# A routed expert stage: block counts in packed words, TensorE's expert loops written out, another queue for the table's store

## What was changed

- The running sums of four experts, 6 bits each, are packed into one integer word, eight words in all, made on VectorE with one multiplication and one reduction. `items_d` and its computation go.
- TensorE's outer loop over pairs and the inner `value_load`s go: the 32 experts are written out in a row, each with a loop over its own number of blocks, counted from zero; the bounds are unpacked from the words by shift and mask in registers. A word is read two experts ahead of its use. The wait for the down weights is worked out from the written-out expert number.
- SyncE reads all eight words once, after the second half of the second expert's gate and up loads, and unpacks its bounds from them.
- The table is stored from ScalarE's queue, after `exp_logits(1)`, and no longer from SyncE's behind the waits for the `x1` stores. It is one DMA, so `s_its` counts to 16.
- GpSimd waits for the `x1` stores after the first three gathers, no longer ahead of clearing `xrow`.
- VectorE reads the number of blocks after it has cleared `hb` and `orow`.

The diff without the declarations of the tiles:

```diff
@@ -42,6 +42,7 @@
 FT = FE // P
 BLK = 64
 EG = E // G
+PACK, SHIFT = 4, 6
 MAX_ITEMS = 2 * SEQ // BLK + E - 1
 NI = MAX_ITEMS + 3
 NONE = 8192
@@ -83,8 +84,7 @@
     modg_d = scratch("modg_d", (P, D // 2))
     x1_d = scratch("x1_d", (SEQ, D))
     h2_d = scratch("h2_d", (SEQ, D))
-    items_d = scratch("items_d", (P, 1), I32)
-    nitems_d = scratch("nitems_d", (1, 3 + E), I32)
+    nitems_d = scratch("nitems_d", (1, 2 + E // 4), I32)
 
     top = ExitStack()
     sems = {}
@@ -1518,17 +1518,13 @@
             def last_item(eng):
                 return eng.value_load(nitems_d[0:1, 0:1], min_val=E - 1, max_val=MAX_ITEMS - 1)
 
-            def turn(eng, i):
-
-                return eng.value_load(items_d[ds(i, 1), 0:1], min_val=1, max_val=E)
-
-            def blocks_before(eng, o):
-
-                return eng.value_load(nitems_d[0:1, ds(2 + o, 1)], min_val=0, max_val=MAX_ITEMS)
-
-            def blocks_through(eng, o):
-
-                return eng.value_load(nitems_d[0:1, ds(3 + o, 1)], min_val=1, max_val=MAX_ITEMS)
+            def packed_word(eng, w):
+
+                return eng.value_load(nitems_d[0:1, 2 + w:3 + w], min_val=0, max_val=(1 << SHIFT * PACK) - 1)
+
+            def blocks_through(words, o):
+
+                return (words[o // PACK] >> (SHIFT * (o % PACK))) & ((1 << SHIFT) - 1)
 
             with nc.Block() as block:
                 def transposes(pe, j, q):
@@ -1642,17 +1638,15 @@
                         sp.wait_ge(s_x1[j], 16)
                     for m in range(4):
                         load_gate_up(sp, 1, m)
-                    sp.wait_ge(s_tab, 1)
-                    sp.dma_start(items_d[:, :], itab[:]).then_inc(s_its, 16)
-                    sp.dma_start(nitems_d[:, :], nit[0:1, :]).then_inc(s_its, 16)
-                    sp.wait_ge(s_its, 32)
-                    n = last_item(sp)
                     sp.wait_ge(s_ids, 1)
                     sp.wait_ge(s_g2, 1)
                     for m in range(4, 8):
                         load_gate_up(sp, 1, m)
+                    sp.wait_ge(s_its, 16)
+                    n = last_item(sp)
+                    words = [packed_word(sp, w) for w in range(E // PACK)]
                     for o in range(1, E):
-                        through = blocks_through(sp, o - 1)
+                        through = blocks_through(words, o - 1)
                         if o + 1 < E:
                             for m in range(8):
                                 if m % 2 == 0:
@@ -1661,7 +1655,7 @@
                         for t in range(FT):
                             sp.wait_ge(s_dt[t], through + 1)
                             load_down(sp, o, t)
-                    sp.wait_ge(s_guq[3], blocks_through(sp, E - 2))
+                    sp.wait_ge(s_guq[3], blocks_through(words, E - 2))
                     sp.dma_start(frow[:], bcast(final_norm_w, D)).then_inc(s_fr, 16)
                     sp.wait_ge(s_os, 16 * n + 16)
                     for j in range(TT):
@@ -1701,7 +1695,7 @@
                         pool.dma_start(h2_d[j * P:(j + 1) * P, :], rows[:, 1, :]).then_inc(s_h2p, 16)
                     pool.wait_ge(s_wou, PIECES - CT)
                     pool.iota(i128[:], [[1, P]], base=0, channel_multiplier=0).then_inc(s_io, 1)
-                    pool.iota(ip[:], [[0, 1]], base=-1, channel_multiplier=1).then_inc(s_io, 1)
+                    pool.iota(ip[:], [[0, 1]], base=0, channel_multiplier=1).then_inc(s_io, 1)
                     pool.iota(iid[:], [[P, TT], [0, 2]], base=1, channel_multiplier=1).then_inc(s_io, 1)
                     pool.wait_ge(s_h2p, 16 * HT)
                     for j in range(HT, TT):
@@ -1709,14 +1703,12 @@
                         pool.dma_start(h2_d[j * P:(j + 1) * P, :], h2_tile(j), accum_op=ALU.add).then_inc(s_h2s[j], 16)
                     for j in range(HT, TT):
                         x1_store(j)
-                    for j in range(TT):
-                        pool.wait_ge(s_x1[j], 16)
                     pool.wait_ge(s_res, 8 * HT)
                     pool.memset(xrow[:], 0.0).then_inc(s_xz, 1)
 
                     pool.wait_ge(s_gp, 32)
                     pool.dma_start(gp[0:1, :], b_mod[:, 5 * D:6 * D], accum_op=ALU.add).then_inc(s_gb, 16)
-                    pool.wait_ge(s_its, 32)
+                    pool.wait_ge(s_its, 16)
                     def gather(i, col):
 
                         pool.tensor_copy(tix[:], col).then_inc(s_tix, 1)
@@ -1747,6 +1739,8 @@
                     pool.wait_ge(s_xt2, 4)
                     gather(2, gix[:, 2:3])
                     n = last_item(pool)
+                    for j in range(TT):
+                        pool.wait_ge(s_x1[j], 16)
                     with pool.Fori(0, n) as i:
                         pool.wait_ge(s_xt2, 2 * i + 6)
                         gather(i + 3, gix[:, ds(i + 3, 1)])
@@ -1819,8 +1813,9 @@
                         last = pe.matmul(ps[:, 1024:1024 + 2 * NI], hot[:, a, :], val[:, a, :, :].rearrange("p v n -> p (v n)"),
                                          start=(a == 0), stop=(a == 2 * TT - 1))
                     last.then_inc(s_ids, 1)
-                    pe.wait_ge(s_its, 32)
+                    pe.wait_ge(s_its, 16)
                     n_items = last_item(pe)
+                    words = [packed_word(pe, 0)]
                     pe.wait_ge(s_gb, 16)
                     pe.wait_ge(s_gws, 1)
                     pe.wait_ge(s_ls, 2)
@@ -1833,28 +1828,30 @@
                     pe.wait_ge(s_xr2, 16)
                     transpose_rows(pe)
 
-                    def block_of(j, par, v):
-                        gate_up(pe, j, par, v)
+                    def block_of(j, o, b):
+                        gate_up(pe, j, o % 2, o + 1)
                         transpose_hidden(pe)
                         pe.wait_ge(s_xr2, 16 * j + 32)
                         transpose_rows(pe)
-                        w = turn(pe, j)
                         pe.wait_ge(s_hT, j + 1)
                         pe.wait_ge(s_or, j + 1)
-                        down(pe, w)
-
-                    with pe.Fori(0, E // 2) as a:
-                        for par in range(2):
-                            with pe.Fori(blocks_before(pe, 2 * a + par), blocks_through(pe, 2 * a + par)) as j:
-                                block_of(j, par, 2 * a + par + 1)
-                    w = turn(pe, n_items + 1)
+                        down(pe, 1 if o == 0 else o + ((b + MAX_ITEMS) >> SHIFT))
+
+                    begin = 0
+                    for o in range(E):
+                        if o % PACK == PACK - 2 and o + 2 < E:
+                            words.append(packed_word(pe, o // PACK + 1))
+                        end = blocks_through(words, o)
+                        with pe.Fori(0, end - begin) as b:
+                            block_of(begin + b, o, b)
+                        begin = end
                     pe.wait_ge(s_g2, 2)
                     pe.wait_ge(s_hb, n_items + 2)
                     pe.transpose(ps[:, BANK_G2:BANK_G2 + P], ident[:], ident[:])
                     transpose_hidden(pe)
                     pe.wait_ge(s_hT, n_items + 2)
                     pe.wait_ge(s_or, n_items + 2)
-                    down(pe, w)
+                    down(pe, E)
 
                 @block.scalar
                 def _(act):
@@ -1950,7 +1947,9 @@
                     evacuate(TT - 1, 3)
                     std(1)
                     exp_logits(1)
-                    act.wait_ge(s_its, 32)
+                    act.wait_ge(s_tab, 1)
+                    act.dma_start(nitems_d[:, :], nit[0:1, :]).then_inc(s_its, 16)
+                    act.wait_ge(s_its, 16)
                     n_items = last_item(act)
                     act.wait_ge(s_g2, 1)
                     act.activation(g2row[:], ps[:, BANK_G2:BANK_G2 + HALF_ROW], ACT.Copy).then_inc(s_g2, 1)
@@ -2165,13 +2164,14 @@
                     dve.wait_ge(s_res, 8 * HT)
                     dve.wait_ge(s_io, 3)
                     order(dve.memset(nit[:, 1:2], 2 * SEQ - 1))
-                    order(dve.memset(nit[:, 2:3], 0))
+                    for a in range(PACK):
+                        order(dve.memset(pw[:, a:a + 1], float(1 << SHIFT * a)))
                     order(dve.tensor_copy(f128[:], i128[:]))
                     order(dve.tensor_copy(fid[:], iid[:]))
                     order(dve.tensor_copy(pf[:], ip[:]))
                     ts(i64[:], i128[:], BLK - 1, None, ALU.bitwise_and)
                     order(dve.tensor_copy(f64[:], i64[:]))
-                    ts(pside[:], pf[:], float(BLK) - 1.5, None, ALU.is_gt)
+                    ts(pside[:], pf[:], float(BLK) - 0.5, None, ALU.is_gt)
                     ts(wE[:], f128[:, 0:E], -1.0, float(E), ALU.mult, ALU.add)
                     ts(w8[:], f128[:, 0:G], -1.0, float(G), ALU.mult, ALU.add)
                     ts(thr[:], f128[:, 0:SEQ // BLK], float(BLK), None, ALU.mult)
@@ -2268,21 +2268,15 @@
 
```

(23 more changed lines are left out.)

## The computation

```python
def hybrid_layer(x, c_act, ...):
    ...
    x = x + g1[:, None, :] * mix                     # mix: conv and SSD groups, out projection
    h = modulate(rms_norm(x, norm2_w), sh2, sc2).reshape(bsz * seq, d)
    idx, gw = grouped_route(h, w_router, router_bias)    # 2 experts of 32 per token, with weights
    y = routed_experts(h, idx, gw, w_gate, w_up, w_down).reshape(bsz, seq, d)
    return x + g2[:, None, :] * y

def routed_experts(h2d, idx, gw, w_gate, w_up, w_down):
    ...                                              # assignments sorted by expert, in padded blocks
    def expert_block(args):
        xb, e = args
        hb = jax.nn.silu(xb @ w_gate[e]) * (xb @ w_up[e])
        return hb @ w_down[e]
    ...
    return jnp.zeros((t, d), h2d.dtype).at[tok_sorted].add(contrib)
```

## Baseline

| what | value |
|---|---|
| median of 3 runs | 3192.32 us |
| the profiled execution's own time | 3175.82 us |
| its span | 3174.0 us |
| TensorE matmul busy | 2638.9 us (83% of the span) |
| VectorE, ScalarE, GpSimd busy | 1323.8, 613.6, 293.8 us |
| gate and up matmuls L1571 | 3136 records, 746.3 us busy, 637 ns each |
| down matmuls L1582 | 1600 records, 368.5 us busy, 615 ns each |
| TensorE granted clock, 1860 to 2060 us | 0.91 of full speed |
| DMA in the same stretch | 0.71 of 16 engines, 267 GB/s |
| HBM read, written | 662.28 MB, 74.01 MB |
| chain that ended last: TensorE, DMA, issue | 46%, 8%, 6% |

### Its profile

How to read it: one execution, slowest core, us unless ns; L and a number is a source line. 1 busy time by engine, 2 the same in 40 slices (tenths; PEclk the granted TensorE clock), 3 DMA queues, 4 the chain that set the end, 5 groups by cost and what they waited for, 6 DMA issues and landing times.

```text
span 3174.0 us, 31116 instructions
## 1 busy us (share of the span) xinstructions
PE 2638.9 (83%) x11851; PEld 1598.4 (50%) x11851; DVE 1323.8 (42%) x1435; ACT 613.6 (19%) x869; POOL 293.8 (9%) x507
## 2 busy tenths in 40 slices
PE   2799999999997779999828787776987779896883
PEld 2577777777686567888713232222322223332331
DVE  5879999987575765444331111110110101111113
ACT  5322222212125633232300000000000000000002
POOL 0000000001111101000000111110110101110110
PEclk8899999999997999999859898898988889998987
DMA  9733333336675445564486767779469985798646
GB/s 330 252 103 100 106 99 99 105 94 211 193 225 188 129 175 184 152 237 171 165 282 275 304 269 286 295 297 367 148 216 375 369 311 195 287 411 353 260 178 259
DMA packets 238484, 718.42 MB, mean 226 GB/s; under 512 B 26256, under 2 KB 120608, under 8 KB 180684
## 3 DMA queue, kind: packets, MB, share of 16 engines
q1 hardware_dynamic: 190098, 552.38, 45.8%
q0 software_dynamic: 37744, 130.08, 14.1%
q10 hardware_dynamic: 10570, 35.05, 2.9%
HBM read 662.28 MB, written 74.01 MB: 232 GB/s over the span
## 4 chain that ended last, share of the span: by engine, by line
PE 46%; DMA 8%; issue 6%; DVE 2%; SPq 1%; ACT 0%; POOL 0%; POOLq 0%; ACTq 0%; DVEq 0%
PE ps L1571 22%; PE ps L1582 11%; PE ps L1771 3%; PE ps L1773 3%; PE ps L1772 3%; DMA ring<-in_w_up_dram 2%; DMA ring<-in_w_gate_dram 2%; PE ps L1590 2%; DMA wraw_o<-in_w_out_dram 1%; DMA x_d<-xb 1%; PE ps L1548 1%; PE ps L1598 1%; SPq L1531 1%; DMA x1f<-x_d 1%; DMA nitems_d<-nit 1%
## 5 line engine op out<-in xcount | busy, mean ns | idle before, releaser
L1571 PE MATMUL ps<-ring,xT 128*64 128x512 f32 x3136 | 746.3, 637 | 242.9 <-issue 149.5
L1571 PEld LDWEIGHTS ps<-ring,xT 128*64 128x64 f32 x3136 | 255.2, 147 | 730.4 <-issue 714.5
L2300 DVE COPY hidT<-ps 128x256 f32<-128x256 f32 x50 | 21.2, 424 | 956.6 <-PE ps L1598 956.6
L1582 PE MATMUL ps<-dring,hidT 128*64 128x512 f32 x1600 | 368.5, 615 | 35.4 <-issue 26.0
L715 PE MATMUL ps<-hh,wih 128*128 128x512 f32 x1056 | 337.0, 400 | 6.2 <-DVE wil L703 6.2
L715 PE MATMUL ps<-hl,wih 128*128 128x512 f32 x1056 | 330.5, 394 | 0.0
L715 PE MATMUL ps<-hh,wil 128*128 128x512 f32 x1056 | 329.9, 393 | 0.0
L1049 DVE SCALAR_TENSOR_TENSOR acc<-u,vcur,acc 128x1024 f32<-128x1024 f32 x240 | 308.3, 1284 | 8.0
L1960 ACT ACTIVATE gsl<-ps 64x512 f32<-64x512 f32 x49 | 29.1, 593 | 1365.0 <-PE ps L1571 1365.0
L1582 PEld LDWEIGHTS ps<-dring,hidT 128*64 128x64 f32 x1600 | 115.1, 141 | 252.1 <-issue 238.7
L715 PEld LDWEIGHTS ps<-hh,wih 128*128 128x128 f32 x1056 | 198.6, 189 | 59.4 <-issue 8.0
(11 more groups left out here) (361 smaller groups left out, 2946.6 us busy)
## 6 DMA issues: line engine op xcount, KB each, us to landing
ring<-in_w_gate_dram SPq DMA_DIRECT2D x128, 1024.0 KB, 13.7
ring<-in_w_up_dram SPq DMA_DIRECT2D x128, 1024.0 KB, 15.8
dring<-in_w_down_dram SPq DMA_DIRECT2D x128, 1024.0 KB, 7.5
wm<-in_w_mod_dram POOLq DMA_DIRECT2D x88, 512.0 KB, 4.2
wraw_i<-in_w_in_dram SPq DMA_DIRECT2D x72, 512.0 KB, 4.9
wraw_o<-in_w_out_dram SPq DMA_DIRECT2D x128, 256.0 KB, 3.4
wmA<-in_w_mod_dram SPq DMA_DIRECT2D x54, 512.0 KB, 5.4
u<-in_w_mod_dram POOLq DMA_DIRECT2D x24, 512.0 KB, 4.7
```

Of the source, the lines that this page charges most:

```text
L1571: last = pe.matmul(ps[rows_, BANK_GU:BANK_GU + FE], xT[:, t, h, :], ring[:, gu_slot(par, 2 * q + kind), FE * k:FE * k + FE], start=(q + k ...
L1582: last = pe.matmul(ps[BLK * half:BLK * half + BLK, BANK_D + 512 * n:BANK_D + 512 * n + 512], hidT[:, t, :], dring[:, t, c0:c0 + 512], star ...
```

## Measured

The kernel after takes 2914.69 us (median of 4 runs, 2911.51 to 2919.73); the kernel before took 3194.88 us beside it (4 runs).

The account below looks back on a forecast made before the run. The expert stage sets the end, limited by TensorE for experts with several blocks and by weight loads for successive one-block experts. 30 + 125 + 15 + 10 - 40 = 140 us off 3192 gives 3050 us, between 2990 and 3125.

Parts of the forecast that it names:

- The start: From complete table to first expert matmul: storing from ScalarE's queue and less TensorE issue start the first expert some 30 us earlier.
- The gaps of issue: TensorE's idle on issue before gate/up (138 us) and down matmuls (22.8 us): written out, about 125 us fall away.
- 40 us given back to weight loads: Expert stage: a TensorE that arrives earlier meets weight loads more often, so 40 us of the gain is lost.
- 15 us from matmuls at a lowered clock behind a gap: TensorE in the expert loops: some 15 us more saved from matmuls no longer running at a lowered clock after a gap.
- 10 us from SyncE's reads of the bounds: SyncE's reads of the bounds, ahead of loads in the chain: removing them returns about 10 us.
- Gaps of about 4 us inside a pair of experts and 10 us where the pair loop goes back: TensorE's expert boundaries: gaps alternate, about 4 us within a pair, about 10 us at the outer loop; written out, 1 to 1.5 each.
- The rival: TensorE's 31 expert transitions: fetching code not just run costs about 15 x 6 us more, ending near 3255 us; slower: 0.05.

## Looking back

### Why the prediction was wrong

The direction and the place were right, and the size was half of what was measured, 140 us against 280. The main cause of the measured gain: TensorE read the two bounds of each expert's block loop from DRAM at addresses made in a register, two dependent loads each, four per expert. These held it for up to 12.7 us where weight loads had just been issued. With the loops already written out, giving these reads fixed addresses took the kernel from 3176.4 to 2966.1 us, 210 of the 280 us.

- **The start, forecast at 30 us: 30 us in the traces, partly by luck.** I took the 16.4 us of the table's store for the weight loads ahead of it and expected some 6 us on ScalarE's queue. With the store moved and both tables kept it took 17.1 us there; the way from the complete table to the first expert matmul shrank from 46.4 us to 37.1 only, and the kernel went from 3198.1 to 3179.2 us. The second table, 128 rows of 4 bytes, was the slow one; without it the store took 4.42 us and the way 16.7 us. The prediction did not price dropping that table.
- **The gaps of issue, forecast at 125 us: the pool was mis-sized, and this is the step that failed.** The prediction took 138 us ahead of the gate and up matmuls and 22.8 us ahead of the down matmuls as idle on issue, of which 125 us would go, and a further 79.8 us as held by the gate weights, as the profile lays it. They were the same thing. At a boundary like the one at 1815.0 us the bound reads ended at 1814.2 us, and the load that the profile names was of the expert after the one that waited; all the waits laid to the gate weights, and one of 12.7 us laid to the up weights, ended 0.8 to 0.9 us after a read. When the addresses of the reads were made fixed, the waits laid to the gate weights fell from 102.6 to 0.6 us with every weight load in place. So reads, of the bounds and ahead of the down matmuls of the turn, account for about 256 us of TensorE's idle time in the expert stage (138 + 26 + 79.8 + 12.7; the 22.8 us are 26 over the whole stage), of which 7 are left: 249 us won, not 125.
- **40 us given back to weight loads, which a TensorE that arrives earlier meets more often: the mechanism is right, the size was 76 us.** Real waits for weights went from 9 us (101.7 laid to them, less 92.5 that were reads) to 85.6. The prediction subtracted 40 us from a pool that lacked 92.
- **15 us from matmuls at a lowered clock behind a gap: 53 us.** TensorE's busy time in the stage fell from 1194.4 to 1141.8 us for the same 5329 instructions. Behind a gap of 9.9 us the 64 gate and up matmuls of a block took 15.8 us and behind none 13.7; behind the gap that ends at 1815.0 us the granted clock was 0.50 in the first 4 us (1.2 of 2.4 GHz) and 0.97 in the next 12. Over the stage it rose from 0.90 to 0.97. With 31 boundaries and further gaps ahead of the down product some 2 us for each would have been nearer.
- **10 us from SyncE's reads of the bounds: not seen.** With SyncE reading each bound by itself again the kernel took 2919.7 us against 2914.7 us, with overlapping intervals.
- **The sum.** In the two traces 249 + 53 - 76 makes 226 us against 225.2 in the expert stage; with 30 at the start and 6 that arose ahead of the block table, the two traces differ by 261 us. The medians differ by 280: the execution that was profiled of the kernel before is faster (3175.8 us) than all its others, and the kernel before varies more from run to run (3182 to 3209 us) than the kernel after.
- **Gaps of about 4 us inside a pair of experts and 10 us where the pair loop goes back: wrong.** The branch back took 0.22 us and lay in a gap of 4 us, not in one of 10. At 17 boundaries twelve weight loads were issued in the gap or just ahead of it, and the gaps are 6.7 to 12.7 us; at the ten where none was they are 2.3 to 4.6 us. With a quarter of the bytes in each load the pointer loads had medians of 1.7 and 1.1 us instead of 4.3 and 3.0.
- **The rival, slower because each written-out expert has to be fetched: it did not occur.** With the loops written out and the reads kept the stage fetched 31 instruction packets of 16 KB where 2 or 3 were fetched before, and the kernel took 3176.4 us against 3179.2. An expert's code is some 15 KB, an estimate from 28 packets more for 30 more experts written out, so a pair has some 30 KB. The Trainium skill ("Advanced Engine Details and Errata", section "ISA Cache") gives TensorE 128 KB, in lines of 16 KB; the trace agrees in that the pair loop of the kernel before caused hardly a fetch.

What could have been read ahead of the change: the instruction rows of the two lines with the bounds. They name `nitems_d_ptr`, give 4.3 and 3.0 us as medians, and show a read ending just ahead of the end of each long gap, whatever the profile names as its cause.

### What to carry to other kernels

A loop bound read from DRAM on the engine that sets the time costs what its latency exceeds the sequencer's lead, at every boundary. Read it at a fixed address: that alone was 210 us here. Reading it early and packing several in a word came on top; what they give was not run apart. Where a wait is laid to a DMA, check whether the engine's own sequencer was there to wait, and whether the DMA carries what the engine needs next: if a register load ended within a microsecond of the gap's end, suspect that load first, and let a run with the load made cheaper decide. Price a removed gap with the slower matmuls behind it, and expect part of it back from the transfers next in line.

### What the runs showed of the hardware

- A read at an address made in a register is two loads on TensorE's sequencer, of the address and then of the value; with a fixed address it is one. In the kernel before and its form with a quarter of the weight traffic the pointer load took 1.06 us at least and up to 5.4 us with full loads, the value load 0.66 us and up to 2.6 us. At a fixed address the value load took 0.51 us at least, 1.5 us at the median.
- A store of 128 rows of 4 bytes to DRAM took 17.1, 16.7 and 18.2 us in three kernels, one row of the table 4.4, 4.5 and 4.6 us in three others, all from the same queue and at the same place of the program.
- With fetches of 27 more instruction packets of 16 KB during the expert stage, the kernel after has 7.1 us of issue in five places in the whole stage.
- In the kernel before the first pointer load of a boundary took 3.4 to 5.1 us at the 17 boundaries with twelve weight loads just issued, and 1.3 to 3.5 us at the ten with none, though at five of these the DMA engines were at least 0.96 busy.
